# First conditioning in four column groups, more than half of its blocks on TensorE, with units of pass 0 between

**Profiler page.** The page is one execution under the profiler, slowest core; times in us unless marked ns, Lnnn a source line. Parts: engine busy times, 40 slices in busy tenths (PEclk is TensorE's granted clock), DMA queues, the critical chain, the costliest instruction groups (busy, mean ns, idle before and its releaser), DMA issues.

```text
span 2496.2 us, 32892 instructions
## 1 busy us (share of the span) xinstructions
PE 2392.7 (96%) x13077; PEld 2071.0 (83%) x13077; DVE 1934.9 (78%) x2130; ACT 1158.8 (46%) x1504; POOL 167.4 (7%) x120
## 2 busy tenths in 40 slices
PE   2599999999999999999999999999999999999998
PEld 2599988888888888888879998888888888888886
DVE  7889898877898898889886578778888565655657
ACT  0264475545434435434436446655543443443442
POOL 0002100010011011010010110001001101101001
PEclk9999999999999999999999999999999999999999
DMA  9998577877898898999866546678788666656663
GB/s 388 393 336 300 148 267 261 292 273 270 291 345 308 290 348 306 316 315 313 296 201 177 155 118 202 225 261 282 253 289 301 188 190 193 186 189 192 186 192 119
DMA packets 205054, 633.78 MB, mean 254 GB/s; under 512 B 20237, under 2 KB 20965, under 8 KB 203621
## 3 DMA queue, kind: packets, MB, share of 16 engines
q1 hardware_dynamic: 200320, 614.80, 73.1%
q0 software_dynamic: 3008, 16.32, 1.7%
q10 hardware_dynamic: 1572, 0.56, 0.1%
HBM read 629.50 MB, written 2.10 MB: 253 GB/s over the span
## 4 chain that ended last, share of the span: by engine, by line
PE 90%; DVE 5%; DMA 2%; issue 1%; ACT 1%; SPq 0%; DVEq 0%; ACTq 0%
PE PS L1658 46%; PE PS L1684 17%; PE PS L1686 8%; PE PS L1626 8%; PE PS L1667 4%; DMA RAW<-in_w_ada 2%; PE PS L1640 2%; DVE ACC L1082 1%; DVE WL L1091 1%; PE PS L1715 1%; PE PS L1558 1%; PE PS L1591 1%; DVE CV L1298 0%; DVE ACC L985 0%; DVE MS L1315 0%
## 5 line engine op out<-in xcount | busy, mean ns | idle before, releaser
L686 ACT ACTIVATE WH<-RAW 128x1024 fp32r<-128x1024 f32 (+1 forms) x800 | 831.8, 1044 | 1082.6 <-PE PS L1658 554.6
L1091 DVE TENSOR_TENSOR WL<-RAW,WH 128x1024 fp32r<-128x1024 f32 (+1 forms) x800 | 992.0, 1247 | 431.8 <-ACT WH L686 430.6
L1684 PE MATMUL PS<-HT,WH 128*128 128x512 f32 x1792 | 632.5, 398 | 0.0
L1686 PE MATMUL PS<-HT,WL 128*128 128x256 f32 x1792 | 502.5, 280 | 0.0
L1684 PEld LDWEIGHTS PS<-HT,WH 128*128 128x128 f32 x1792 | 336.5, 188 | 82.3 <-issue 0.5
L985 DVE SCALAR_TENSOR_TENSOR ACC<-ADR,CT,ACC 128x1024 f32<-128x1024 f32 x300 | 392.0, 1307 | 12.3 <-DMA ADR<-in_w_ada 10.4
L1658 PE MATMUL PS<-WH,T2h 128*128 128x512 f32 x1208 | 374.2, 391 | 0.0
L1658 PE MATMUL PS<-WL,T2h 128*128 128x512 f32 x1208 | 372.1, 389 | 0.0
L1658 PE MATMUL PS<-WH,T2l 128*128 128x512 f32 x1208 | 372.0, 389 | 0.0
L1686 PEld LDWEIGHTS PS<-HT,WL 128*128 128x128 f32 x1792 | 338.4, 189 | 0.7 <-issue 0.5
L1658 PE MATMUL PS<-WH,HT 128*128 128x512 f32 x1024 | 288.7, 395 | 0.6 <-issue 0.6
(11 more groups left out here) (297 smaller groups left out, 2035.1 us busy)
## 6 DMA issues: line engine op xcount, KB each, us to landing
RAW<-in_w SPq DMA_DIRECT2D x512, 512.0 KB, 4.1
ADR<-in_w_ada SPq DMA_DIRECT2D x320, 512.0 KB, 5.5
RAW<-in_w_in SPq DMA_DIRECT2D x192, 512.0 KB, 3.9
RAW<-in_w_ada SPq DMA_DIRECT2D x64, 512.0 KB, 15.9
RAW<-in_w_out SPq DMA_DIRECT2D x64, 512.0 KB, 4.9
RAW<-in_w_in SPq DMA_DIRECT2D x32, 264.0 KB, 2.7
GB<-in_b_ada POOLq DMA_DIRECT2D x8, 512.0 KB, 7.3
LNG<-in_ln_g POOLq DMA_DIRECT2D x4, 1024.0 KB, 6.9
```

The lines of the kernel that those rows point to most:

```text
L686: act.activation(WH[:, wh_slot(layer, n), 0:w], RAW[:, k, 0:w], ACT.Copy).then_inc(hi_done.sem, 1)
L1091: tt(WL[:, k, 0:w], RAW[:, k, 0:w], WH[:, wh_slot(layer, n), 0:w].bitcast(F32), ALU.subtract).then_inc(lo_done.sem, 1)
L1684: mm(bank(p, j)[:, :], WH[:, wh, cols], HT[:, kt, :, :], start=kt == 0, stop=False, skip_group_check=True)
L1686: ins = mm(bank(p, j)[:, SEQ:2 * SEQ], WL[:, wl, cols], HTh[:, kt, :], start=False, stop=kt == KT - 1, skip_group_check=True)
```

**Old kernel.**

| | us |
|---|---|
| median of three runs | 2496.95 (2496.78 to 2497.36) |
| profiled execution, its own time | 2498.01 |
| its span in the profile | 2496.2 |
| TensorE (PE) busy | 2392.7 (96%) |
| VectorE (DVE) busy | 1934.9 (78%) |
| ScalarE (ACT) busy | 1158.8 (46%) |

**Reference program.**

```python
cond = jax.nn.silu(c)                       # (1, 2048)
for l in range(DEPTH):                      # DEPTH = 2
    ada = (cond @ w_ada[l] + b_ada[l])[:, None, :]          # w_ada[l]: 2048 x 12288
    sh_m, sc_m, g_m, sh_f, sc_f, g_f = jnp.split(ada, N_ADA, axis=-1)
    h = x * (1.0 + sc_m) + sh_m
    y = hybrid_mixer(h, ...)                # begins with proj = h @ w_in
    x = layer_norm(DEEPNORM_ALPHA * x + (1.0 + g_m) * y, ...)
    h = x * (1.0 + sc_f) + sh_f
    y = jnp.square(jax.nn.relu(h @ w1[l])) @ w2[l]
    x = layer_norm(DEEPNORM_ALPHA * x + (1.0 + g_f) * y, ...)
```

**Modification.** The 64 blocks are taken in another order: the first 32 are the first halves of shift and scale, and groups 2 and 3 hold 512 columns of each. Of every group of sixteen, eight or twelve blocks go to TensorE in batches of four: each block is the moving operand of two matmuls of 512 columns, with its element column of `silu(c)` broadcast to 32 stationary columns, and the four blocks of a batch write to four 32-partition strips of one PSUM bank. The other 28 blocks stay on VectorE. ScalarE copies the four strips out and TensorE adds them to the VectorE sum. The load queue issues units 0 to 11 of pass 0 between blocks 39 and 63 (the last 16 blocks use the seven `RAW2` slots alone), and TensorE works on units 0 to 10 between the batches. The conditioning groups that follow are spread from unit 7 on instead of unit 0. The core of the diff:

```diff
+PRO_ROUNDS = 3
+PRO_UNITS, PRO_SPLITS = 11, 14
+BATCHES = [(0, 4), (6, 10), (16, 20), (22, 26), (32, 36), (38, 42), (48, 52), (53, 57), (58, 62)]
+BY_VECTOR = [a for a in range(64) if not any(a0 <= a < a1 for a0, a1 in BATCHES)]
+UNITS_AFTER = {39: (0,), 41: (1,), 43: (2,), 45: (3,), 49: (4,), 51: (5,), 53: (6,), 55: (7,), 57: (8,), 59: (9,),
+               61: (10,), 63: (11,)}
...
-ADA_PLAN = [[(6, 0, 18), (7, 19, 34), (8, 35, 50), (9, 75, 92), (4, 93, 106), (5, 107, 134),
+ADA_PLAN = [[(6, 7, 20), (7, 21, 34), (8, 35, 50), (9, 75, 92), (4, 93, 106), (5, 107, 134),
...
-        PACC = [[ACC, W("ACC2", 24, [P, UW])], [W("ACC3", 28, [P, UW]), W("ACC4", 4, [P, UW])]]
+        PACC = [ACC, W("ACC3", 28, [P, UW])]
+        ROWS = W("ROWS", 24, [P, UW])
+        FOUR = sb("FOUR", [P, 1])
...
+            if layer == 0 and s == 0:
+                return work(0, kt // 2 % 2)
+            return work(s * FF0, 3 if kt == 1 else kt // 2 % 4)
...
+            if a >= PRO_ROUNDS * PRO_SLOTS:
+                i = (a - PRO_ROUNDS * PRO_SLOTS) % (PRO_SLOTS - RAW_SLOTS)
+                rounds = PRO_ROUNDS + (a - PRO_ROUNDS * PRO_SLOTS) // (PRO_SLOTS - RAW_SLOTS) + 1
+                return RAW2[:, i, :], raw2_in[i].sem, 16 * rounds
+            i, rounds = a % PRO_SLOTS, a // PRO_SLOTS + 1
+            if i < RAW_SLOTS:
+                return RAW[:, i, :], raw_in[i].sem, 16 * rounds
+            return RAW2[:, i - RAW_SLOTS, :], raw2_in[i - RAW_SLOTS].sem, 16 * rounds
+        def pro_used(a):
+            for i, (a0, a1) in enumerate(BATCHES):
+                if a0 <= a < a1:
+                    return pro_pe.sem, i + 1
+            return ada_mac.sem, 2 + BY_VECTOR.index(a) + 1
+        def pro_before(a):
+            if a >= PRO_ROUNDS * PRO_SLOTS:
+                return a - (PRO_SLOTS - RAW_SLOTS)
+            return a - PRO_SLOTS
+        def pro_bank(g, h):
+            return PB[(2, 0, 6, 6)[g] + h]
...
-                    sp.wait_ge(ada_mac.sem, a - PRO_SLOTS + 3)
-                dst, arrived = pro_slot(a)
-                sp.dma_start(dst, w_ada_r[(a % 16) * P:(a % 16 + 1) * P, (a // 16) * UW:(a // 16 + 1) * UW]
-                             ).then_inc(arrived, 16)
+                    sp.wait_ge(*pro_used(pro_before(a)))
+                dst, arrived, _ = pro_slot(a)
+                src = w_ada_r[(a % 16) * P:(a % 16 + 1) * P, 0:2 * D]
+                if a < 32:
+                    src = src[:, a // 16 * D:a // 16 * D + UW]
+                else:
+                    dst = dst.rearrange("p (t n) -> p t n", t=2)
+                    src = src.rearrange("p (t n) -> p t n", t=2)[:, :, UW + (a // 16 - 2) * 512:UW + (a // 16 - 1) * 512]
+                sp.dma_start(dst, src).then_inc(arrived, 16)
+                for n in UNITS_AFTER.get(a, ()):
+                    raw_load(0, n, w_in_r[n * P:(n + 1) * P, COL0[0]:COL0[0] + UW])
             for layer in range(DEPTH):
                 for p in range(FF0):
                     for kt in range(KT):
                         n = p * KT + kt
+                        if layer == 0 and n <= UNITS_AFTER[63][-1]:
+                            continue
...
+            def first_rows(g):
+                act.wait_ge(pro_pe.sem, sum(a0 < 16 * g + 16 for a0, _ in BATCHES))
+                if g:
+                    act.wait_ge(ada_sum.sem, g)
+                for h in range(2):
+                    ins = act.activation(ROWS[:, h * 512:(h + 1) * 512], pro_bank(g, h)[:, :], ACT.Copy)
+                ins.then_inc(pro_rows.sem, 1)
+            first_rows(0)
...
+            first_rows(1)
             act.activation(ACT_IDLE[:, :], PT[:, 0:1], ACT.Identity)
-            for n in range(2):
+            for b in range(3):
+                h_tiles(0, 0, b)
+            hi_split(0, 0)
+            h_tiles(0, 0, 3)
+            hi_split(0, 1)
+            first_rows(2)
+            for n in range(2, PRO_SPLITS):
                 hi_split(0, n)
-            h_tiles(0, 0, 0)
-            for n in range(2, W_SLOTS):
-                hi_split(0, n)
+                if n in (5, 7):
+                    h_tiles(0, 0, (n + 3) // 2)
+                if n == 10:
+                    first_rows(3)
+            h_tiles(0, 0, 6)
...
-            for a in range(64):
-                if a == 32:
-                    tables()
-                if a == 16:
-                    dve.wait_ge(pro_pt.sem, 1)
-                if a == 40:
-                    tables_end()
-                    layer_cols(0)
-                block_, arrived = pro_slot(a)
-                chains = 2 if a < 48 else 1
-                acc, k = PACC[a // 16 % 2][a % chains], a % 16
-                dve.wait_ge(arrived, 16 * (a // PRO_SLOTS + 1))
-                if k < chains:
-                    if a >= 32:
-                        dve.wait_ge(ada_sum.sem, a // 16 - 1)
-                    ins = ts(acc[:, :], block_, CT[:, k:k + 1], None, ALU.mult)
-                else:
-                    dve.wait_ge(ada_mac.sem, a + 3 - chains)
-                    ins = stt(acc[:, :], block_, CT[:, k:k + 1], acc[:, :], ALU.mult, ALU.add)
-                ins.then_inc(ada_mac.sem, 1)
-                if a >= 16 and a % 16 == 8:
-                    ada_out(a // 16, (a // 16 - 1) * 8, PB[3])
...
+            def first_mul(a):
+                block_, arrived, count = pro_slot(a)
+                acc, k = PACC[a // 16 % 2], a % 16
+                dve.wait_ge(arrived, count)
+                if k == 4:
+                    if a >= 32:
+                        dve.wait_ge(ada_sum.sem, a // 16 - 1)
+                    ins = ts(acc[:, :], block_, CT[:, k:k + 1], None, ALU.mult)
+                else:
+                    dve.wait_ge(ada_mac.sem, 2 + BY_VECTOR.index(a))
+                    ins = stt(acc[:, :], block_, CT[:, k:k + 1], acc[:, :], ALU.mult, ALU.add)
+                ins.then_inc(ada_mac.sem, 1)
+            def first_muls(blocks):
+                for a in blocks:
+                    if a in BY_VECTOR:
+                        first_mul(a)
+            def first_out(g):
+                if g < 2:
+                    ada_out(g + 1, 16 * g, pro_bank(g, 0))
+                    return
+                dve.wait_ge(ada_sum.sem, g + 1)
+                c0 = 8 + 4 * (g - 2)
+                both = slice(c0, c0 + 32)
+                out, bias = (x[:, both].rearrange("p (t n) -> p t n", t=2)[:, :, 0:4] for x in (ADA, PT))
+                tt(out, pro_bank(g, 0)[:, 0:8].rearrange("p (t n) -> p t n", t=2), bias, ALU.add).then_inc(ada_cols.sem, 1)
+            def first_cols(g, t0, t1):
+                dve.wait_ge(ada_cols.sem, g + 1)
+                ts(SC[:, 0, t0:t1], ADA[:, 16 + t0:16 + t1], 1.0, None, ALU.add)
...
+            first_muls(range(0, 16))
+            dve.wait_ge(pro_pt.sem, 1)
+            tables()
+            first_muls(range(16, 22))
+            first_out(0)
+            tables_end()
+            layer_cols(0)
+            first_muls(range(22, 32))
+            first_out(1)
+            first_cols(1, 0, 8)
+            h_lo(0, 0, 0)
+            first_muls(range(32, 38))
+            h_lo(0, 0, 1)
+            h_lo(0, 0, 2)
             lo_split(0, 0)
-            ada_out(4, 24, PB[3])
-            sub_layer_cols(0, 0)
-            for n in range(1, 4):
+            first_muls(range(38, 43))
+            h_lo(0, 0, 3)
+            lo_split(0, 1)
+            first_muls(range(43, 44))
+            lo_split(0, 2)
+            first_muls(range(44, 46))
+            lo_split(0, 3)
+            first_muls(range(46, 48))
+            lo_split(0, 4)
+            first_out(2)
+            first_cols(2, 8, 12)
+            first_muls(range(48, 53))
+            lo_split(0, 5)
+            lo_split(0, 6)
+            h_lo(0, 0, 4)
+            lo_split(0, 7)
+            first_muls(range(53, 58))
+            h_lo(0, 0, 5)
+            for n in range(8, 12):
                 lo_split(0, n)
-            h_lo(0, 0, 0)
-            for n in range(4, W_SLOTS):
-                lo_split(0, n)
+            first_muls(range(58, 64))
+            lo_split(0, 12)
+            first_out(3)
+            first_cols(3, 12, 16)
+            lo_split(0, 13)
+            h_lo(0, 0, 6)
...
-            for q in range(4):
-                if q:
-                    pe.wait_ge(ada_cols.sem, q)
-                else:
-                    pe.wait_ge(pro_in.sem, 16 * 6)
-                if q == 3:
-                    pe.wait_ge(ada_mac.sem, 60 + 2)
-                    for b in range(4):
-                        x_transpose(0, 0, b)
-                pe.wait_ge(ada_mac.sem, 16 * (q + 1) + 2)
-                for i in range(8):
-                    cols = slice(i * P, (i + 1) * P)
-                    even, odd = PACC[q % 2]
-                    ins = mm(PB[3][:, i:i + 1], even[:, cols], ones, start=True, stop=q == 3)
-                    if q < 3:
-                        ins = mm(PB[3][:, i:i + 1], odd[:, cols], ones, start=False, stop=True)
```

(137 more changed lines are left out.)

1 line of the change is left out of this document (removed).

**Effect.** The edit cost 0.64% of the run time.

The changed kernel takes 2514.27 us, the median of four runs (2509.32 to 2515.45), against 2497.15 us before (2496.78 to 2498.90): a ratio of 1.0064, 95% interval 1.0052 to 1.0076. It is 17 us slower. The profiled execution is the fastest of the four (2509.32 us, span 2507.5 us), so the trace shows 11.3 us of the 17.

What follows compares the result with a forecast made beforehand. Two engines in turn bound the first 150 us: DMA full from 20 to 90 us, TensorE busy from 104 us. Gross gain 20.5 us, less about 3 and 2, net about 15: 2482 us, range 2476 to 2492.

Steps and rivals of the forecast that it cites:

- A gross gain of 20.5 us: pass 0 ends near 129 us.: Pass 0: with unit 11 starting near 114 us, five units are left, so it ends near 129 instead of 149.5 us.
- Waits of the load queue on the batches take another 2 us.: Load queue, first 150 us: its waits on the batches give back 2 us of the gross gain.
- Two or three more conditioning blocks in pass 1, about 3 us.: Pass 1: conditioning blocks begun at unit 7 instead of 0 bring in two or three more, 1.28 us each, about 3 us.
- the way to the other side: TensorE: column tiles do not overlap, 66 us precede early units, loads stall, pass 0 ends no earlier: 2503 us; slower 0.08.
- VectorE did have room: VectorE, first 150 us: 36 multiplies of about 1.28 us fall away, ten splits of 1.22 us move forward.

**Why the prediction was wrong.**

**The main cause.** The prediction followed the 64 blocks of the first conditioning and the units of pass 0. The next conditioning group, number 6, entered it only as two or three more blocks in pass 1: it is sixteen blocks, which VectorE multiplies and whose sum TensorE does in its order in pass 1, at unit 20 (unit 18 before). VectorE begins them at 135.4 us instead of 110.1 us, because in its order they stand behind the last sums of the first conditioning and the split of unit 13. They then need 41.4 us of loads, splits and multiplies, TensorE stands 8.0 us for them, and pass 2 starts 9.9 us later than before; that delay stays to the end (11.3 us in the profiled execution). With only three multiplies of the group put ahead of the last sums it began 7.9 us earlier, pass 2 started 5.6 us and pass 7 6.3 us earlier, and the kernel took 2507.9 instead of 2514.3 us; with six more places for the last blocks as well it took 2504.1 us. What costs is the late work and not the place of the sum: with the sum moved from unit 20 to unit 34, pass 2 started at 193.0 us, 17.4 us earlier, but passes 2 to 6 took 14.8 us longer and the kernel 2511.5 us. No run won all of the 17 us back, and none put group 6 alone back to where it was (VectorE's loop over the units, in which it stands, begins behind the split of unit 13).

**"A gross gain of 20.5 us: pass 0 ends near 129 us."** This step, that eleven units done early leave only five after the last block, failed. Pass 1 started at 149.8 us, 5.0 us earlier than before. (The end of pass 0 before was also misread: it was 154.8 us, not 149.5 us.) Unit 11 began at 132.4 us, not near 114 us: the last block was used at 125.6 us instead of 109 us, and the sums behind it took 6.6 us, with a granted clock of 0.57 on average from 125 to 137 us.

**"Waits of the load queue on the batches take another 2 us."** This term was far off: the queue waited 12.4 and 10.4 us for the batches, and 21.7 us for the first multiply of group 6. The queue issues in order, and a place whose block waits for a batch of four holds up everything behind it; 7.3 MB fewer had arrived by 140 us. Yet removing the first two waits (thirteen places instead of seven) gave only 3 us, inside the interval, because the queue then stood as long at the third.

**"Two or three more conditioning blocks in pass 1, about 3 us."** Mis-sized: pass 1 takes 60.5 us instead of 45.6 us. By the plan three more multiplies stand there (18 instead of 15), but in time nine of group 6 fell into it instead of one. In the prediction's own sum the gross gain was 5.0 us and 14.9 us were given back, which makes the 9.9 us by which pass 2 starts later. The prediction saw DMA at 0.95 and VectorE at 37.3 of 40.5 us there, and still took the first 20 us as free to gain. About as much has been loaded when pass 2 starts in both kernels (75.2 MB before, 73.0 MB now), and the kernel before had the queue nearly full to 200 us: 75.0 MB, which at 408 GB/s is 184 us. By this estimate the loads left at most 16 us to gain. With 6.4 MB of group 6 not loaded the kernel took 2505.0 us; with the multiplies cut instead it took 2512.8 us. So bytes bound this stretch first, and VectorE's work is close behind.

**What was right.** The column tiles, the blocks of a batch in their four strips, do run side by side: 144 of their records take 25.8 us of TensorE's busy time, where 17 to 22 us were forecast and 66 us were the way to the other side. At a granted clock of 1.00 (1.92 us a batch) the nine batches would take 17.3 us; some ran at 0.50 (3.64 us). The way to the slower side that the prediction named (tiles that do not overlap, loads stalled behind them) had the right side for the wrong reason: the queue did stall behind TensorE's order, but because of places and order, not because the tiles are slow. VectorE did have room (39.1 us busy of the 70 us from 20 to 90 us, 67.0 us before), and the room brought nothing: what it could have done there, group 6, was put behind.

**What mixing the units in was worth.** With the units loaded behind all blocks and all else as changed, the kernel took 2513.9 us and pass 2 started at 210.5 us, the same as with them between the blocks. Eleven units done early neither helped nor hurt while group 6 came as late.

**Left open.** The trace shows 11.3 us of the 17. The three other runs of the changed kernel were 4 to 6 us longer than the profiled one, and no trace shows where. Their granted clock, averaged over the run, is 0.982 to 0.984, in the profiled run 0.985; of the six runs with thirteen places and three multiplies ahead, the three faster ones have 0.984 or 0.985, the three slower ones 0.981 or 0.982. So longer runs go with a lower clock, and the profiles show such a stretch: with thirteen places alone, and with the units behind the blocks, the clock was 0.83 from 420 to 430 us (1.00 in the kernels before and after), and passes 2 to 6 took 283.8 and 280.7 us instead of 277.4 us. That this is where the rest of the 17 us went is not shown. The low clock of the last sums could not be taken away by keeping TensorE busy in its waits (2512.4 us); the same number of sums took 3.5 us at a clock of 1.00, so by this estimate it costs 3 us. No run put the blocks that TensorE took back on VectorE.

**What to carry to other kernels.**

Before moving work forward, follow every stream that shares the bound engine up to the next point where the busy engine must stop in its order: here that was a conditioning sum at unit 20, not the first unit. Count the bytes that must have arrived by that point; if the queue is already nearly full up to it, reordering loads can gain at most its gaps. In an in-order load queue, put a load whose place is freed late behind loads whose places are free, and do the multiply that frees a place before a wait, not after it.

**What the runs showed of the hardware.**

Four matmuls in the four column strips start within 0.02 us of each other (TensorE in the kernel with thirteen places for the last blocks and three multiplies of group 6 put ahead):

```profile
116.01 0.62 PE L1861 MATMUL PS<-RAW3a,CT 128*32 128x512 f32 x1
116.01 0.62 PE L1861 MATMUL PS<-RAW3b,CT 128*32 128x512 f32 x1
116.02 0.62 PE L1861 MATMUL PS<-RAW3c,CT 128*32 128x512 f32 x1
116.03 0.62 PE L1861 MATMUL PS<-RAW,CT 128*32 128x512 f32 x1
```

The Trainium skill's page "TensorE: Matmul & The Clock Gate" (Part 3: Packing small matmuls) says that small matmuls on different tiles of the array run concurrently, and gives a speedup of 2.38 times for three column tiles. The trace agrees on the overlap, now with four. In the changed kernel one batch of 16 records took 1.92 us at a granted clock of 1.00 and 3.64 us at 0.50.

The granted clock can fall in the middle of a row of matmuls without a gap. In the kernel with the units behind the blocks, the last sums, matmuls of one column each, go from one pair every 0.22 us to one every 0.43 us:

```profile
101.64 0.36 PE L1850 MATMUL PS<-FOUR,ROWS 128*128 128x1 f32 x2
101.86 0.45 PE L1851 MATMUL PS<-K,ACC 128*128 128x1 f32 x2
102.17 0.57 PE L1850 MATMUL PS<-FOUR,ROWS 128*128 128x1 f32 x2
102.60 0.56 PE L1851 MATMUL PS<-K,ACC 128*128 128x1 f32 x2
```

TensorE had stood 4.85 us before the batch ahead of these sums and 1.18 us before the sums. In the changed kernel the sums of group 2 follow a unit without a gap, and they kept one pair every 0.22 us to the end:

```profile
89.82 0.28 PE L1860 MATMUL PS<-FOUR,ROWS 128*128 128x1 f32 x2
...
93.08 0.36 PE L1861 MATMUL PS<-K,ACC 128*128 128x1 f32 x2
93.31 1.20 PE L1724 MATMUL PS<-HT,WH 128*128 128x256 f32 x8
```

So matmuls of one column alone did not make it fall there; what the fall answered to is not shown. In the kernel with the units behind the blocks the unit that follows then starts at the lower of the two levels (1.2 and 2.4 GHz): its first eight matmuls take 2.06 us, those of a later unit 1.12 us.
